# Hybrid encoder layer on eight cores: attention by 4 x 32 key tiles, gate projections moved between attention units

## The chip, the cores and the metric

One Trainium2 chip, eight cores. Each core runs the same program on its own quarter of one of the two sequences; no core talks to another. The metric is the device time of the slowest core in microseconds (us). Engines: TensorE (PE in the rows, PEld its weight loads), VectorE (DVE), ScalarE (ACT), GpSimd (POOL) and the queue engine SyncE (SP).

## The reference

One layer over `x` (2 x 8192 x 1024, float32). The tokens of a sequence are a grid of 128 rows and 64 columns.

```python
h = rms_norm(x, norm_mix)
q_a, k_a, v_a, q_b, k_b, v_b, g_a, g_b = split(h @ w_in)   # 512,512,512,512,128,128,1024,1024
q_a, k_a, q_b, k_b = (rms_norm per 64-wide head, with gains)
o_a = neighbourhood_attention(q_a, k_a, v_a, rpb)   # window of 8 rows x 16 columns, clamped at the edges, 8 heads
o_b = sliding_window_attention(q_b, k_b, v_b, sink, t5)    # +-128 tokens, 8 heads, 2 key heads
y = sigmoid(g_a) * (o_a @ w_branch_a) + sigmoid(g_b) * (o_b @ w_branch_b)
x = x + y @ w_out
h = rms_norm(x, norm_ffn)
x = x + (silu(h @ w_gate) * (h @ w_up)) @ w_down           # hidden width 2816
```

## The kernel before

A core owns 2048 tokens in 16 tiles of 128 (two grid rows each) and computes keys and values for 20 tiles, two more on either side. The order of every engine is the order in which the program is written; a helper `W` puts a wait on a semaphore in front of the next instruction of an engine.

Projection (`A_load` to `A_ttr`). For each tile: load, squares on ScalarE (L378), reciprocal root on GpSimd (L382, L385), scaling on VectorE (L394), eight transposes on PE (L405), a copy to `hT` (L410). Then `A_groups` runs up to nine column groups of `Win` against it (L438, eight 128x512 matmuls per group): query A, key A, value A, query B, key and value B, and four gate groups. A gate group goes through a sigmoid on ScalarE (L476) and is stored to a DRAM scratch `gts`. Query and key groups are copied (L450), squared (L456) and summed per head (L459); one GpSimd power over 26 columns (L488) serves the whole tile; `A_normalize` (L510) and `A_ttr` (L529) follow one tile later. The weights come in nine column pieces of `w_in` (L320), cast from float32 to bf16 by GpSimd's DMA.

Attention. Its tables of exp(bias) are loaded after the last projection group (L585 to L590) into space that `Win` held. 128 slots, five of kind A and three of kind B per tile: a slot is a pair of one query tile and one key tile for eight heads. `emit_S` runs eight score matmuls (L669), an exponential of 128x1024 on ScalarE (L674) and a multiply by the table on VectorE (L684); `emit_PV`, two slots behind, runs eight value matmuls of 65 columns (L702), the 65th being the sum. A finished tile is normalised (L711 to L724).

Branches and output projection, per tile (`B_otr`, `B_ymm`, `B_ytr`, `B_x2mm`, `B_norm`, `B_h2tr`): transposes of the attention output, branch products (L836, L839), gates read back from DRAM and multiplied (L847, L848, L852), transposes, the output product (L876), the residual add (L882), the second norm (L892, L894, L897, L902) and its transposes. GpSimd issues pieces of the gate and up weights of the FFN beside this (`issue_wg_prefetch`).

FFN: four passes over 512 tokens; a pass has 22 pairs of gate and up products (L989, L994), silu (L999), multiply (L1003), then the down products of four tiles (L1016) and the add (L1023). All FFN weights stay in SBUF; the last pieces are loaded when the stage before has ended (L942, L948).

## Time and profile before

| | |
|---|---|
| median of three runs | 1158.89 us (1158.58 to 1158.92) |
| span of the profiled execution, slowest core (core 5) | 1154.5 us |
| spans of the eight cores there | 1145.3 to 1154.5 us |
| PE busy | 1015.5 us (88%) |
| ScalarE busy | 436.0 us (38%) |
| VectorE busy | 408.5 us (35%) |
| GpSimd busy | 149.2 us (13%) |

Busy time is what an engine spent in instructions; a share over the whole span mixes stages with different limits, so the rows below go by stage. A group of instructions is given with its count, its busy time in all and the mean of one in ns; behind the bar stands the idle time of its engine ahead of the group and what ended it. A PE record's duration includes the way through the array, so the distance between starts is the better price of a matmul.

### The profile page before, as it was taken

The page shows a single profiled execution, that of the slowest core. Times are in us where ns is not written, and L with a number is a line of the kernel's source. Part 1 is how long each engine was busy: PE and PEld are TensorE (multiplying, and loading weights), DVE is VectorE, ACT ScalarE, POOL GpSimd, SP SyncE. Part 2 cuts the span into 40 slices and gives each one's busy share as a digit, 9 for nine tenths or more (in the row PEclk, how much of TensorE's full clock was granted, in tenths as well). Part 3 has the DMA queues.
Part 4 walks back from the last instruction along what each step waited for, and adds up shares of the span by engine and source line. Part 5 has one row for each costly group of instructions (what it writes and reads, how often), then busy time and mean ns, then how long its engine had stood idle before and what let it go on. Part 6 is the DMA issues. An engine that isn't in the chain of part 4 may idle for free.

```text
span 1154.5 us, 17781 instructions; the slowest of 8 cores (1145.3 to 1154.5 us)
## 1 busy us (share of the span) xinstructions
PE 1015.5 (88%) x6674; PEld 518.3 (45%) x6674; DVE 408.5 (35%) x639; ACT 436.0 (38%) x660; POOL 149.2 (13%) x151
## 2 busy tenths in 40 slices
PE   1479999999954878778988859999999999999998
PEld 0135455555433556554444424444444444444443
DVE  1114343344423777665666631111221111111211
ACT  2235566565536888982444331110111011101110
POOL 5312333323350000000111101000000000000000
PEclk9689999999975785658999989999999999999999
DMA  9982222221117820005999929903100310030002
GB/s 163 170 141 58 67 69 70 70 72 52 55 23 149 140 45 3 1 2 155 236 236 230 236 85 167 171 1 110 37 1 1 110 36 1 2 115 31 1 19 91
DMA packets 49219, 98.67 MB, mean 85 GB/s; under 512 B 4208, under 2 KB 29808, under 8 KB 48752
## 3 DMA queue, kind: packets, MB, share of 16 engines
q0 software_dynamic: 18048, 35.65, 19.8%
q1 hardware_dynamic: 31088, 61.88, 16.2%
q8 instruction: 55, 0.90, 0.3%
q14 instruction: 28, 0.23, 0.1%
HBM read 108.01 MB, written 25.17 MB: 115 GB/s over the span
## 4 chain that ended last, share of the span: by engine, by line
PE 70%; DMA 12%; DVE 5%; ACT 5%; issue 5%; POOL 1%; another core or an unknown queue 0%; DVEq 0%; SPq 0%; ACTq 0%; POOLq 0%
PE ps L438 21%; PE ps L989 13%; PE ps L994 13%; PE ps L1016 13%; DMA Win<-w_in 4%; ACT PR L674 4%; DMA gsh<-gts 3%; PE ps L876 2%; DMA out<-xt 2%; PE ps L702 2%; DVE PT L684 2%; PE ps L669 2%; PE ps L529 1%; DMA tabAsb<-tabA 1%; DVE xt L882 1%
## 5 line engine op out<-in xcount | busy, mean ns | idle before, releaser
L438 PE MATMUL ps<-Win,hT 128*128 128x512 bf16 (+1 forms) x1232 | 264.2, 376 | 29.5 <-DMA Win<-w_in 29.5
L438 PEld LDWEIGHTS ps<-Win,hT 128*128 128x128 bf16 x1232 | 121.6, 100 | 167.4 <-issue 44.4
L999 ACT ACTIVATE sgb<-ps 128x512 f32<-128x512 f32 x88 | 52.5, 597 | 361.2 <-PE ps L994 361.2
L989 PE MATMUL ps<-h2T,Wg 128*128 128x512 bf16 x704 | 168.0, 382 | 1.7 <-ACT h2T L914 1.7
L994 PE MATMUL ps<-h2T,Wu 128*128 128x512 bf16 x704 | 166.5, 379 | 0.0
L1016 PE MATMUL ps<-Wd,uT 128*128 128x512 bf16 x704 | 152.6, 379 | 0.0
L1003 DVE TENSOR_TENSOR uT<-ps,sgb 128x512 bf16<-128x512 f32 x88 | 60.9, 692 | 249.9 <-ACT sgb L999 249.9
L674 ACT ACTIVATE PR<-ps 128x1024 bf16<-128x1024 f32 x128 | 127.2, 1024 | 18.0 <-PE ps L669 15.7
L459 DVE TENSOR_REDUCE ssq<-sq 128x2 f32<-128x128 f32 (+1 forms) x70 | 40.8, 583 | 203.8 <-ACT sq L456 203.8
L989 PEld LDWEIGHTS ps<-h2T,Wg 128*128 128x128 bf16 x704 | 69.1, 98 | 85.8 <-issue 3.6
L994 PEld LDWEIGHTS ps<-h2T,Wu 128*128 128x128 bf16 x704 | 69.0, 98 | 83.6 <-issue 0.8
L1016 PEld LDWEIGHTS ps<-Wd,uT 128*128 128x128 bf16 x704 | 69.0, 98 | 83.0
L488 POOL TENSOR_TENSOR rstd<-rstd,mhalf 128x26 f32<-128x26 f32 x20 | 90.8, 4542 | 3.0
L684 DVE TENSOR_TENSOR PT<-PR,tabAsb 128x1024 bf16<-128x1024 bf16 x80 | 54.4, 689 | 37.3 <-ACT PR L674 32.7
L1023 DVE TENSOR_TENSOR x2t<-ps,x2t 128x1024 f32<-128x1024 f32 x16 | 19.6, 1225 | 131.8 <-PE ps L1016 131.8
L476 ACT ACTIVATE gsb<-ps 128x512 bf16<-128x512 f32 x64 | 38.2, 597 | 64.3 <-PE ps L438 64.3
L876 PE MATMUL ps<-Wout,yTb 128*128 128x512 bf16 x256 | 59.6, 387 | 0.0
L702 PE MATMUL ps<-VA,PT 128*128 128x65 bf16 x640 | 44.5, 228 | 15.8 <-DVE PT L684 14.2
L669 PE MATMUL ps<-QAT,KAT 64*128 64x128 bf16 x640 | 42.4, 271 | 14.9 <-ACT PR L674 13.3
L450 ACT ACTIVATE raw<-ps 128x128 f32<-128x128 f32 (+1 forms) x70 | 36.3, 518 | 50.6 <-PE ps L438 50.6
L702 PEld LDWEIGHTS ps<-VA,PT 128*128 128x128 bf16 x640 | 33.6, 118 | 31.1 <-issue 29.9
L836 PE MATMUL ps<-Wba,oTb 128*128 128x512 bf16 x128 | 33.8, 387 | 9.0 <-ACT oTb L824 9.0
(83 smaller groups left out, 823.3 us busy)
## 6 DMA issues: line engine op xcount, KB each, us to landing
xt<-xe SPq DMA_DIRECT2D x36, 512.0 KB, 5.0
Win<-w_in POOLq DMA_DIRECT2D x8, 1024.0 KB, 41.1
gts<-gsb SPq DMA_DIRECT2D x64, 128.0 KB, 1.7
gsh<-gts SPq DMA_DIRECT2D x32, 256.0 KB, 6.6
out<-xt SPq DMA_DIRECT2D x16, 512.0 KB, 6.0
x2t<-out SPq DMA_DIRECT2D x16, 512.0 KB, 3.7
out<-x2t SPq DMA_DIRECT2D x16, 512.0 KB, 2.7
Wg<-w_gate POOLq DMA_DIRECT2D x8, 704.0 KB, 8.6
```

What stands on the lines that cost most here:

```text
L438: ins = PE.matmul(pb[:, 0:w], lhsT=hT[b][:, c * 128:(c + 1) * 128], rhs=Win[:, c, a:bb], start=(c == 0), stop=(c == 7))
L488: tok_rstd[e] = ev_p.inc(POOL.tensor_tensor(out=rstd[par][:, 0:26], in0=rstd[par][:, 0:26], in1=mhalf[:, 0:26], op=ALU.pow))
L669: ins = PE.matmul(pS[:, cb * 128:(cb + 1) * 128], lhsT=lhsT, rhs=rhs, start=True, stop=True)
L674: tE = ev_exp.inc(ACT.activation(out=PR[n % 3][:], in_=pS, func=AF.Exp))
L684: tA = ev_add.inc(DVE.tensor_tensor(out=PT[n % 3][:], in0=PR[n % 3][:], in1=tb, op=ALU.mult))
L702: ins = PE.matmul(o_ap, lhsT=PT[n % 3][:, cb * 128:(cb + 1) * 128], rhs=rhs, start=(j == 0 and h % 4 == 0), stop=(j == nslot - 1 and h % 4 ...
L876: ins = PE.matmul(pX[:, c * 512:(c + 1) * 512], lhsT=yTb[b][:, k * 128:(k + 1) * 128], rhs=Wout[:, k, c * 512:(c + 1) * 512], start=(k == ...
L989: PE.matmul(pG, lhsT=Wg[:, c, j * 128:(j + 1) * 128], rhs=h2T[:, c, u * 512:(u + 1) * 512], start=(c == 0), stop=(c == 7))
L994: ins = PE.matmul(pU, lhsT=Wuj[:, c, jj * 128:(jj + 1) * 128], rhs=h2T[:, c, u * 512:(u + 1) * 512], start=(c == 0), stop=(c == 7))
L999: tsl = ev_silu.inc(ACT.activation(out=sgb[s][:], in_=pG, func=AF.Silu))
L1003: tu = ev_u.inc(DVE.tensor_tensor(out=uT[:, j, :], in0=pU, in1=sgb[s][:], op=ALU.mult))
L1016: ins = PE.matmul(pD[:, c * 512:(c + 1) * 512], lhsT=uT[:, j, i * 128:(i + 1) * 128], rhs=Wd[:, j, c * 512:(c + 1) * 512], start=(j == 0), ...
```

## The change

Tokens are permuted on the host so that a tile of 128 holds its two grid rows as eight blocks of 2 x 8. All weights are laid out on the host so that each piece is contiguous per partition.

Projection comes in two parts. First, for the 20 tiles in batches of four, the groups value A, key A and key/value B; then query A and query B for the 16 own tiles from a kept `hT` of all tokens. Each group has its own power on GpSimd over eight columns (two for key B). Value A goes to a DRAM scratch `vscr` and is read back as key tiles of 4 rows x 32 columns.

Attention A runs 80 units: two halves of the heads, four column blocks, ten key tiles. A unit has four score matmuls of up to 192 columns (queries of up to 12 rows x 16 columns), one exponential of up to 128x768, a multiply, and, for every second unit, sixteen value matmuls; its output is transposed and written over `QAT`. Gate groups (the weights are the stationary side, 512 tokens stream) stand between the units: tanh on ScalarE, scaling and shift on GpSimd, a store to `gts`. Attention B runs in 48 slots with two score matmuls of 512 columns; 24 slots stand with the remaining gates behind A, 24 between the steps of the next stage.

Branch products come out transposed: `emit_Y` makes both products for 128 output features x 512 tokens, VectorE multiplies with the gates, GpSimd adds into `yT`, and `emit_X` uses `yT` directly, a half tile at a time. The transposes of the attention output and of y are gone. FFN weights come in 22 gate/up and 22 down pieces as their space becomes free; the last thirteen gate/up pieces are issued behind the last branch product, the down pieces in the FFN's first pass.

```diff
-        if own:
-            glist = ["qA", "g0", "kA", "g1", "vA", "g2", "qB", "g3", "kvB"]
+    for e0 in range(0, NE, 4):
+        for gname in ("vA", "kA", "kvB"):
+            for e in range(e0, e0 + 4):
+                if gname != "kvB" or 1 <= e <= 18:
+                    steps.append((e, gname))
+    n1a = len(steps)
+    for gname in ("qA", "qB"):
+        for e in range(2, 18):
+            steps.append((e, gname))
...
-                tsg = ev_sq.inc(ACT.activation(out=gsb[s][:], in_=pb[:, 0:512], func=AF.Sigmoid))
+        tt_ = ev_th.inc(ACT.activation(out=th[i][:], in_=bank(bk), func=AF.Tanh, scale=0.5))
...
+        W("pool", tt_)
+        W("pool", sg_free[i])
...
+        ts = ev_sg.inc(POOL.tensor_scalar(out=sg[i][:], in0=th[i][:], scalar1=0.5, scalar2=0.5,
+                                          op0=ALU.mult, op1=ALU.add))
...
-        tp = ev_p.inc(POOL.tensor_scalar(out=rstd[par][:, 0:26], in0=ssq[par][:, 0:26],
+        tp = ev_p.inc(POOL.tensor_scalar(out=rstd[s4][:, 0:nh], in0=ssq[s4][:, 0:nh],
...
+    unitsA = [(hh, cb, kt) for hh in range(2) for cb in (0, 3, 1, 2) for kt in range(10)]
...
+        for pl in range(2):
+            p = 2 * hh + pl
+            for par in range(2):
+                hp = 64 * par
+                ins = PE.matmul(bank(b0 + par)[:, pl * nq:(pl + 1) * nq],
+                                lhsT=KAT[hp:hp + 64, p, kt * 256 + 4 * SPAN[cb]:kt * 256 + 4 * SPAN[cb] + 128],
+                                rhs=QAv[hp:hp + 64, p, 2 * q0:2 * q1 + 2, 32 * cb:32 * cb + 32],
+                                start=True, stop=True)
...
+        while gcount < NGA * (n + 1) // len(unitsA):
+            emit_gate(gcount)
+            gcount += 1
...
-            t1 = ev_cmb.inc(DVE.tensor_tensor(out=usb[c][:], in0=pa, in1=gsh[c][:, 0, :], op=ALU.mult))
...
-            t3 = ev_cmb.inc(DVE.tensor_tensor(out=ytok[b][:, c * 512:(c + 1) * 512], in0=pbk, in1=usb[c][:], op=ALU.add))
...
+        t1 = ev_cmb.inc(DVE.tensor_tensor(out=t1s[i][:], in0=bank(ba), in1=gl[k % 3][:, 0:512], op=ALU.mult))
...
+        tok_yT[(u, c)] = ev_ya.inc(POOL.tensor_tensor(out=yT[u % 2][:, c, :], in0=t1s[i][:], in1=t2s[i][:],
+                                                      op=ALU.add))
...
+        if s == ("Y", 3, 7):
+            W("pool", tok_ylast)
+            for j in range(9, 21):
+                issue_gu(j)
+            W("pool", tok_yT[(3, 7)])
+            issue_gu(21)
...
-        tkn = EV('wd%d' % k0).inc(POOL.dma_start(out=Wd[:, k0:k1, :], in_=w_down_v[:, k0:k1, :]), dma=True)
+        tok_wd[j] = EV("wd%d" % j).inc(POOL.dma_start(out=WD[j][:], in_=w_dn[j]), dma=True)
```

How instructions move is shown at three places. The first is PE in the projection, around one own tile before (`hb` is the scaled input, `qn` the normalised queries and keys, 13 transposes of them):

```order
L405 MATMUL ps<-ident,hb_70 128x128 x8
L438 MATMUL ps<-Win,hT_71 128x512 x64
L438 MATMUL ps<-Win,hT_71 128x256 x8
L529 MATMUL ps<-ident,qn_76 128x128 x13
L405 MATMUL ps<-ident,hb_69 128x128 x8
```

and in the middle of a batch of four tiles now:

```order
L391 MATMUL ps<-WvA,hT 128x512 x8
L391 MATMUL ps<-WkA,hT 128x512 x16
L370 MATMUL ps<-ident,hb_78 128x128 x8
L461 MATMUL ps<-ident,qn_89 128x128 x4
L391 MATMUL ps<-WkvB,hT 128x256 x8
```

The 64 wide matmuls of a tile have become 16, and the transposes of a key group stand three groups behind it instead of a tile.

The second is PE in attention, before (a score slot and a value slot in turn):

```order
L702 MATMUL ps<-VA,PT_94 128x65 x8
L669 MATMUL ps<-QAT,KAT 128x128 x8
L702 MATMUL ps<-VA,PT_95 128x65 x8
L669 MATMUL ps<-QBT,KBT 128x128 x8
L702 MATMUL ps<-VA,PT_93 128x65 x8
```

and now (L650 scores, L700 values, L726 transposes of an output, L752 a gate group):

```order
L726 MATMUL ps<-ident,ot_117 128x128 x2
L650 MATMUL ps<-QAT,KAT 128x192 x4
L752 MATMUL ps<-hT,wgr_75 128x512 x8
L700 MATMUL ps<-VA,PT_106 128x65 x4
L700 MATMUL ps<-VA,PT_101 128x65 x4
L700 MATMUL ps<-VA,PT_105 128x65 x4
L700 MATMUL ps<-VA,PT_102 128x65 x4
L752 MATMUL ps<-hT,wgr_76 128x512 x8
```

Eight wide gate matmuls have come between the score and value groups, 64 such blocks in all.

The third is VectorE in the branch stage, before (L882 the residual add, L902 the scaling of the second norm, L847 to L852 the gate products and their sum):

```order
L852 TENSOR_TENSOR ytok_103<-ps,usb_112 128x512
L882 TENSOR_TENSOR xt_0_100<-ps,xt_0_100 128x1024
L902 SCALAR_TENSOR_TENSOR h2b_104<-xt_0_100,rs_60,gvec 128x1024
L847 TENSOR_TENSOR usb_111<-ps,gsh_113 128x512
L848 TENSOR_TENSOR ps<-ps,gsh_113 128x512
```

and now (L1048 the add of a half tile, L1072 the scaling, L1015 and L1019 the gate products):

```order
L1015 TENSOR_TENSOR t1s_143<-ps,gl_148 128x512
L1019 TENSOR_TENSOR t2s_145<-ps,gl_148 128x512
L1048 TENSOR_TENSOR xt_1_137<-ps,xt_1_137 128x512
L1072 SCALAR_TENSOR_TENSOR h2b_139<-xt_1_137,rs_62,gvec 128x1024
L1015 TENSOR_TENSOR t1s_142<-ps,gl_146 128x512
L1019 TENSOR_TENSOR t2s_144<-ps,gl_146 128x512
```

The add is split in two, the sum of the two products has left VectorE, and the scaling still stands directly behind the add and ahead of the next products.

## Rows read from the trace of the kernel before

**Rows 1.** The page, TensorE's granted clock, tenths in 40 equal slices.

```profile
PEclk9689999999975785658999989999999999999999
```

**Rows 2.** Table by stretch: from:to us, length, busy (count) per engine, clock, DMA share, GB/s.

```profile
0.00:83.00 83.00, 35.21 (x162) 15.73 (x163) 12.08 (x21) 21.93 (x40) 24.99 (x30) 0.81 0.97 157
83.00:321.00 238.00, 238.00 (x1397) 123.38 (x1396) 94.71 (x165) 141.92 (x286) 81.78 (x61) 1.00 0.21 66
321.00:353.00 32.00, 13.40 (x78) 6.96 (x76) 6.68 (x14) 9.10 (x19) 15.50 (x7) 0.71 0.28 58
353.00:520.00 167.00, 128.83 (x2037) 93.14 (x2038) 113.50 (x208) 144.19 (x148) 3.45 (x5) 0.64 0.30 51
520.00:692.00 172.00, 142.18 (x894) 72.12 (x891) 101.03 (x128) 65.01 (x80) 19.34 (x44) 0.96 0.75 198
692.00:1154.50 462.50, 457.88 (x2112) 207.02 (x2112) 80.46 (x104) 53.83 (x89) 4.18 (x5) 0.99 0.22 56
```

Engines in this table: PE, PEld, DVE, ACT, POOL, in this order.

**Rows 3.** Timeline, first two groups: start us, length us, engine, line; idle before, releaser.

```profile
20.84 3.36 PE L438 MATMUL ps<-Win,hT 128*128 128x512 bf16 x8 [3.28 <-DMA Win<-w_in]
...
34.77 3.23 PE L438 MATMUL ps<-Win,hT 128*128 128x512 bf16 x8 [10.56 <-DMA Win<-w_in]
```

**Rows 4.** Chain that ended last: start us, length us, what.

```profile
82.99 14.69 PE ps L438 x72
98.85 14.69 PE ps L438 x72
...
770.46 37.99 PE ps L1016 x176
```

**Rows 5.** Groups of instructions, shapes kept apart, whole span.

```profile
L674 ACT ACTIVATE PR<-ps 128x1024 bf16<-128x1024 f32 x128 | 127.2, 1024 | 18.0 <-PE ps L669 15.7
L488 POOL TENSOR_TENSOR rstd<-rstd,mhalf 128x26 f32<-128x26 f32 x20 | 90.8, 4542 | 3.0
L684 DVE TENSOR_TENSOR PT<-PR,tabAsb 128x1024 bf16<-128x1024 bf16 x80 | 54.4, 689 | 37.3 <-ACT PR L674 32.7 <-PE ps L702 3.7
L476 ACT ACTIVATE gsb<-ps 128x512 bf16<-128x512 f32 x64 | 38.2, 597 | 64.3 <-PE ps L438 64.3
...
L847 DVE TENSOR_TENSOR usb<-ps,gsh 128x512 f32<-128x512 f32 x32 | 21.9, 685 | 16.0 <-PE ps L839 9.1 <-DMA gsh<-gts 6.9
...
L385 POOL TENSOR_TENSOR rsx<-rsx,mhalf 128x1 f32<-128x1 f32 x20 | 10.9, 547 | 3.0
...
L599 ACT ACT_TABLE_LOAD x1 | 1.3, 1283 | 0.0
```

**Rows 6.** Timeline of PE in attention, 384 to 385 us.

```profile
384.02 0.42 PE L702 MATMUL ps<-VA,PT 128*128 128x65 bf16 x8 [0.93 <-DVE PT L684]
384.37 0.41 PE L669 MATMUL ps<-QBT,KBT 64*128 64x128 bf16 x8
384.71 0.43 PE L702 MATMUL ps<-VA,PT 128*128 128x65 bf16 x8
```

**Rows 7.** Timeline of VectorE in the branch stage, one tile's add and scaling.

```profile
537.61 1.23 DVE L882 TENSOR_TENSOR xt<-ps,xt 128x1024 f32<-128x1024 f32 x1 [1.09 <-PE ps L876]
...
541.34 1.28 DVE L902 SCALAR_TENSOR_TENSOR h2b<-xt,rs,gvec 128x1024 bf16<-128x1024 f32 x1 [2.50 <-POOL rs L897]
```

**Rows 8.** A weight transfer (count, KB, us to landing), and GpSimd's issues of weights.

```profile
Wu<-w_up POOLq DMA_DIRECT2D x1, 2816.0 KB, 25.1
...
L320 POOL DMA_DIRECT2D Win<-w_in x9 | 8.1, 927 | 0.2 <-issue 0.2
```

**Rows 9.** Timeline: small GpSimd steps, one of them beside a VectorE operation.

```profile
12.74 1.28 DVE L394 SCALAR_TENSOR_TENSOR hb<-xt,rsx,gvec 128x1024 bf16<-128x1024 f32 x1 [9.69 <-POOL rsx L385]
12.89 1.18 POOL L382 TENSOR_SCALAR rsx<-ssqx 128x1 f32<-128x1 f32 x1 [0.32 <-ACT junk L378]
...
20.13 0.19 POOL L382 TENSOR_SCALAR rsx<-ssqx 128x1 f32<-128x1 f32 x1
...
320.96 0.23 POOL L485 TENSOR_SCALAR rstd<-ssq 128x26 f32<-128x26 f32 x1 [10.03 <-DVE ssq L459]
```

More of the change, by code:

```diff
@@ L25 @@
 TOTAL = SB_TOP - MYBASE
+_TILE_ORDER = np.arange(128).reshape(2, 8, 8).transpose(1, 0, 2).reshape(128)
 def _t5_bucket(rel):
@@ L115, in _build_tabB @@
+    return np.ascontiguousarray(out.reshape(128, 6 * HS))
+def _build_tabB(t5):
+    out = np.full((3, 128, 8, 128), NEG, dtype=np.float32)
+    k = _TILE_ORDER[:, None]
+    q = _TILE_ORDER[None, :]
     for jb in range(3):
@@ new lines, in build_program @@
+    steps = []
+    for e0 in range(0, NE, 4):
[7 more added lines that the diff above has]
+            steps.append((e, gname))
+    x_stat(0)
+    x_stat(1)
+    x_scale(0)
+    x_tr(0)
+    first_of = {e: steps.index((e, "vA")) for e in range(NE)}
+    recs = []
+    tab_it = table_steps()
@@ new lines, in build_program @@
+    N = len(steps)
+    for n in range(N, N + 3):
+        for q in pending:
+            if q[0] == n - 1 and q[1] is not None:
+                normalize(q[1])
+            if q[0] == n - 3 and q[1] is not None:
+                to_features(q[1])
+    for _ in tab_it:
+        pass
+    end_1a = [tok_grp[(19, "vA")], tok_grp[(19, "kA")], tok_grp[(18, "kvB")], tok_hT[NE - 1], tok_vst[-1],
+              tok_vst[-2], tok_vst[-3], tok_a4[NE - 1]]
+    end_qA = tok_grp[(17, "qA")]
+    end_qB = tok_grp[(17, "qB")]
@@ new lines, in flush_B @@
+    def flush_B(bo):
+        for rec in bq["ot"]:
+            emit_OTB(rec[1])
+        bq["ot"] = []
+        for k in bq["pv"]:
+            rec = emit_PVB(k, bo)
+            if rec is not None:
+                emit_OTB(rec)
+        bq["pv"] = []
+    W("dve", end_A)
+    NB2 = 24
+    g0 = gcount
+    for n in range(NB2):
+        step_B(n, 2 * (n % 2), 4)
+        if n < 9:
+            issue_stage3(n)
+        while gcount < g0 + (64 - g0) * (n + 1) // NB2:
+            emit_gate(gcount)
+            gcount += 1
@@ L878, in B_x2mm, with emit_X @@
+    def emit_X(t_, half):
+        u, i = t_ // 4, t_ % 4
+        b = t_ % 3
+        bk = next_bank()
+        W("pe", [tok_yT[(u, c)] for c in range(8)])
+        W("pe", bank_tok[bk])
+        W("pe", tok_wy["out"])
+        for k in range(8):
+            ins = PE.matmul(bank(bk), lhsT=yT[u % 2][:, k, i * 128:(i + 1) * 128],
+                            rhs=Wout[:, k, half * 512:(half + 1) * 512], start=(k == 0), stop=(k == 7))
         tx_ = ev_x2mm.inc(ins)
-        yT_free[b] = tx_
+        if i == 3 and half == 1:
+            yT_free[u % 2] = tx_
```

1536 lines of the change are left out of this document (819 added, 717 removed).

## Prediction, made before the changed kernel was run

> **What bounds the kernel now.** I read the page's slices first, then a table by stage, then for each stage the rows that show what ends its waits. The slices of TensorE's granted clock (PE in the rows) stand at 9 tenths in slices 4 to 11 and at 8 or 9 from slice 19 on; between, where attention runs, at 5 to 8 [rows 1]. The table [rows 2] gives six stretches of the 1154.5 us span:
> - 0 to 83, loading: PE works 35 of 83 us while the transfers run at 0.97. The first two weight pieces land at 20.8 and 34.8 [rows 3]; a wait, not work, sets this stretch.
> - 83 to 321, projection: PE is busy for all of it at clock 1.00. One token tile takes 98.85 - 82.99 = 15.86 us, 14.69 of them 72 weight matmuls [rows 4]. So a 128x512 matmul costs 14.69/68 = 0.216 (64 wide ones and 8 of half width), and the 21 transposes cost 1.17/21 = 0.056 each.
> - 321 to 353, changeover: PE works 13 of 32 us.
> - 353 to 520, attention: ScalarE works 144 of 167 us; the exponential of one 128x1024 slot is 1.02 us, 128 times [rows 5]. PE's clock averages 0.64, between its two levels.
> - 520 to 692, branches and output projection: PE works 142 of 172 us, transfers are at 0.75.
> - 692 to the end, FFN: PE works 458 of 462. A block of 176 matmuls takes 37.99 [rows 4], again 0.216 each.
>
> **Part by part.** The sum is made against the span. The median, 1158.9, lies 4.4 above the profiled span, and I add the same 4.4 at the end. Prices for ScalarE follow from two rows [rows 5]: 512 elements 0.60, 1024 elements 1.02, so 0.17 plus 0.083 per 100 elements.
>
> *Start, to the end of the first four tiles: 48 us.* The first three weight pieces keep their sizes, only their layout changes. I let them land as before, 20.8 and 34.8, the third, half as large, some 5 to 7 later. Four value groups at 3.36 (the first row of [rows 3]) end at 34, four key groups and four half-width ones end near 48. Lower bound 42 (pieces land earlier), upper 58 (other input tiles queue with them). Before, 83 us held three tiles.
>
> *Other 16 tiles of value and key projection: 90 us.* PE work of one tile is 16 x 0.216 + 8 x 0.108 + 13 x 0.056 = 5.05. ScalarE has two 1024 passes, three 512, three 128 and a read: 4.9, close behind. The chain to watch is GpSimd's reciprocal root: 26 columns 4.54, one column 0.55 [rows 5], so 0.16 per column and 1.67 for eight; with the step ahead of it 2.1 per key group. Four key groups stand in a row, 1.73 apart on PE, and PE's transposes come only three groups behind; by the fourth GpSimd is about 2.4 us late. So (4 x 5.05 + 2.4)/4 = 5.65 per tile. Bounds 5.05 (81) and 6.5 (104).
>
> *32 query groups: 69 us.* PE needs 1.73 + 0.22 = 1.95 a group, GpSimd 2.15: it sets the pace. Bounds 62 and 77. The 64 gate groups, 64 x 1.73 = 111 us of PE, are gone from here.
>
> *Changeover: 10 us,* against 32. Tables and value tiles are loaded during the query groups. What is left is the last group's chain (0.6 + 0.7 + 2.1 + 0.7 and a transpose, about 5) and the first gate weights: their issue stands behind GpSimd's last root, and PE stops in order at the first gate. Bounds 6 and 14.
>
> *Attention A, 80 units with 46 gates: 129 us.* ScalarE: 48 exponentials of 768 (0.81), 16 of 512 and 16 of 256 make 55 us; 46 tanh passes 27, 32 copies of 256 elements 12: 94 in all. PE: at full clock eight score matmuls take 0.34 and eight value matmuls 0.35 [rows 6], 0.044 each. Value matmuls: 512 x 0.044 = 23; scores: 320 with on average 154 columns, 17 (14 to 26, by whether the two row halves overlap); 64 transposes 4; gates 46 x 1.73 = 80. Sum 123, above ScalarE's 94, so PE becomes the bound. The waits of an in-order engine add 5%: 129. Bounds 121 and 150. VectorE's multiplies, by 0.69 for 1024 [rows 5], make 41 and the normalisations some 26; covered.
>
> *First half of attention B with 18 gates: 4 + 51 us.* The drain of A (exponential, multiply, value matmul, normalisation) costs about 4. PE: 24 x (0.30 + 0.35) + 31 + 2 = 49; the two wide score matmuls have no row, 0.22 if their halves overlap, 0.43 if not. ScalarE: 24 x 1.02 + 8 x 0.6 + 18 x 0.6 = 40. Bounds 48 and 60.
>
> *Branches, output projection and second half of B: 160 us.* PE needs 512 x 0.216 + 16 B work + 9 transposes = 135. VectorE counts here. Before, between the end of the residual add (537.61 + 1.23) and the scaling of the same tile (541.34) lie 2.5 us in which VectorE stands [rows 7]; the changed order puts the scaling ahead of the next products, so it stands again. Per tile with B: four products 2.76 (0.69 each, [rows 5]), two adds 1.38, the scaling 1.28, 2.7 B multiplies 1.84, a share of B's normalisation 1.1, together 8.4, plus 2.5 less one overlapped multiply: 10.2, against PE's 9.5. So: entry 5, eight steps without output projection 17, seven tiles x 10.2 = 71, B's end 3, five tiles without B x 8 = 40. Then the tail: thirteen weight DMAs are issued by GpSimd ahead of the reciprocal root of tile 11; an issue of 1 MB cost it 0.93 [rows 8], so up to 12 us stand before VectorE's scaling, and four more tiles follow at 1.38 + 2.5 + 1.28 = 5.1. PE has 17 us of work there; I take 24. Sum 160. Bounds 140 and 185.
>
> *FFN: 461 us.* Same 2112 matmuls, 456; the half-clock first block and the drain ahead of it go, the last store stays. Its weights now arrive during it: 13 pieces of 0.52 MB and 22 of 0.26 MB, 12.6 MB from the last branch product to the end of the first gate pass, 26 + 76 = 102 us. The large up-weight piece of before moved 2816 KB in 25.1 us [rows 8], 115 MB per ms, so 109 us; the window of its slices ran faster. I take no stall; bounds 0 and 15.
>
> Sum: 48 + 90 + 69 + 10 + 129 + 4 + 51 + 160 + 461 = 1022; **1026** with the 4.4. All lower bounds together give 967, all upper ones about 1138.
>
> Two prices stand only in the Trainium skill. "GPSIMD Engine Reference", section 3.1, has 769 ns for 512 elements of a one-input operation and 4497 ns for 2048 of a two-input add, and section 4.1 gives elementwise work to VectorE. By that estimate a gate's scaling and a branch sum cost GpSimd about 0.8 and 1.1 us, and the sum stays 1022.
>
> **Rivals.**
> - *Everything hides* (PE-bound in each stage): 967 to 990. For it: the projection of before ran 238 of 238 us. Against: three stages here have a second engine within 10% of PE. 12%.
> - *The in-order chains cost their upper bounds* in the projection and the branch stage: 1026 + 14 + 8 + 21 + 25 = 1094; range 1065 to 1115. For it: VectorE's 2.5 us stand is in the trace already. 13%.
> - *PE stays at 1.2 GHz in attention.* The stretch of before had 0.64 with small matmuls [rows 2]. Eight wide matmuls then cost 3.36 [rows 3] instead of 1.73: 64 x 1.63 = 104, and the small ones up to 832 x 0.044 = 37 more: 1130 to 1167, about no change. Against: the two stretches with wide matmuls have 1.00 and 0.96, and here 111 of 172 us of PE's work are wide. 5%, half of it for only a part of the time.
> - *GpSimd's scaling of the gates sets the pace: slower.* Each gate's 128x512 result passes GpSimd before its buffer is free. No row has this size. Rows [rows 9]: 26 columns 0.23, one column 0.19, so 1.0 by the slope; 4.5 if all of the 0.23 scaled. And a one-column step took 1.18 beside a VectorE operation with two SBUF operands, six times its 0.19. Attention with gates has 180/64 = 2.8 us per gate; above that GpSimd sets the pace, and above 180 + 133 = 313, or 4.9 per gate, the kernel is slower than before. At 5.7 it is 1026 + 185 = 1211. I take 1.2, near the slope. 6%.
> - *Tanh and exponential need a table load at each change.* A load is 1.28 [rows 5]. Two per gate put 46 x 2.56 = 118 on ScalarE in A (212 against 129) and 46 in B (86 against 51): 1026 + 83 + 35 = 1144. Before loads three times in all, each where another function first appears, and no row has tanh. 2%. By "ScalarE: Activation LUTs", section "Table sets: the hidden batching unit", both lie in one set and the cost is one load; no run here shows it yet.
>
> **How the numbers follow.** Forecast 62%, its own range 990 to 1065; the rivals 12, 13, 5, 6 and 2%. The range 970 to 1100 holds the forecast, most of the first rival and most of the second, about 8 in 10. Measurements of this kernel tell apart about 0.2%, 2 us. Faster: 62 + 12 + 13 + 2 + half of the clock's 5, about 0.91; within 0.2% the rest of that, 0.02; slower 0.07.
>
> **What would show it.** Right: the first matmul near 20 us; query groups 2.1 apart with GpSimd busy throughout; PE over 90% busy at clock 1.00 in attention with a gate every 2.8 us; a stand of VectorE behind each residual add; the FFN's first pass without a gap, starting near 560. Wrong: a scaling on GpSimd above 2.8 us, table loads in attention, clock near 0.5 there, or waits of PE for gate or down weights.

## The result

The changed kernel is slower: 1194.5 us (1194.1 to 1195.9), 1.029 times the kernel before, 95% interval 1.025 to 1.034. The forecast was 1026, range 970 to 1100, with 0.07 for slower. Executions in which the cores of one die run at a lower clock than the others are left out of every time here.

The span of the profiled execution is 1193.0 us. First the table by stretch of the changed kernel, columns as in [rows 2] (from:to us, length, busy and count for PE, PEld, DVE, ACT, POOL, then granted clock, DMA share, GB/s). The cuts are the end of the last group of the first four tiles; the first matmul of the query groups, of attention A, of attention B, of the branch products and of the output projection; the start of the last output product; and the first FFN matmul. Each is rounded to a full us.

```profile
0.00:67.00 67.00, 30.63 (x154) 16.62 (x157) 14.97 (x22) 23.78 (x39) 19.66 (x42) 0.87 0.77 173
67.00:210.00 143.00, 98.17 (x559) 55.16 (x566) 45.46 (x78) 61.90 (x134) 61.95 (x105) 0.84 0.27 68
210.00:281.00 71.00, 65.34 (x379) 30.62 (x384) 42.33 (x69) 47.26 (x77) 61.77 (x70) 0.98 0.27 76
281.00:412.00 131.00, 123.38 (x1241) 62.38 (x1261) 59.73 (x170) 81.97 (x156) 34.15 (x58) 0.96 0.34 75
412.00:496.00 84.00, 61.04 (x418) 26.85 (x423) 24.27 (x48) 39.02 (x53) 18.39 (x32) 0.86 0.46 93
496.00:537.00 41.00, 24.45 (x107) 9.23 (x108) 14.88 (x23) 5.12 (x5) 13.90 (x13) 0.79 0.78 186
537.00:711.00 174.00, 133.27 (x761) 60.85 (x775) 90.35 (x134) 51.56 (x68) 49.37 (x68) 0.86 0.46 131
711.00:727.00 16.00, 2.14 (x16) 0.95 (x14) 2.83 (x4) 2.15 (x4) 0.74 (x2) 0.71 1.01 188
727.00:1193.00 466.00, 457.01 (x2086) 207.99 (x2128) 81.73 (x105) 56.83 (x93) 12.47 (x24) 0.99 0.21 57
```

Read it by rows in which no engine is full. In 210 to 281, 281 to 412 and 727 to the end PE is busy 92 to 98% of the time at clock 0.96 or more. In 67 to 210 no engine passes 70%, in 412 to 496 none passes 73%, and the clock is at 0.84 and 0.86, a mean between its two levels of 1.2 and 2.4 GHz. What is lost there goes to waits, and to work at the lower clock. In 711 to 727 PE works 2 of 16 us, while the transfers run at 1.01. The page's row of the granted clock, in 40 slices, shows the same places:

```profile
PEclk9878888997999988878887987999999999999999
```

Against [rows 1] the low clock of the old attention is gone; slices 2 to 7 (projection), 10 (changeover) and, but for slice 23, 15 to 25 (attention B and branches) are low instead.

| part | forecast | changed kernel | kernel of experiment 10 (below) |
|---|---|---|---|
| start and key/value projection | 48 + 90 = 138 | 209.7 | 161.8 |
| query groups | 69 | 71.5 | 71.7 |
| changeover and attention A | 10 + 129 = 139 | 131.2 | 129.5 |
| drain and first half of B | 4 + 51 = 55 | 83.3 | 56.2 |
| branches, output, second half of B | 160 | 231.3 | 174.4 |
| FFN | 461 | 466.0 | 465.4 |
| sum | 1022 | 1193.0 | 1058.9 |

The cuts are the same places, not rounded; the last column is the kernel of experiment 10. Of the 171 us that the forecast lacked, 72 lie in the projection, 28 in the first half of B, 71 in the branch stage; the other parts cancel.

### The profile page after: what moved, and what is told of

Its sections match the earlier page's. It is cut to its first block, busy times and chain, and to the rows that moved or that the text cites. A ratio compares the mean times of both kernels' runs of the same rounds, so it can differ in the third digit from the quotient of the medians.

```text
span 1193.0 us, 17086 instructions; the slowest of 8 cores (1184.2 to 1193.0 us)
## 1 busy us (share of the span) xinstructions
PE 995.4 (83%) x5704; PEld 470.7 (39%) x5810; DVE 376.5 (32%) x648; ACT 369.6 (31%) x626; POOL 272.4 (23%) x411
## 3 DMA queue, kind: packets, MB, share of 16 engines
q0 software_dynamic: 10944, 33.17, 16.8%
## 4 chain that ended last, share of the span: by engine, by line
PE 66%; issue 9%; POOL 7%; DMA 7%; DVE 6%; ACT 5%; DVEq 0%; SPq 0%; POOLq 0%; ACTq 0%; another core or an unknown queue 0%
PE ps L1193 13%; PE ps L1196 13%; PE ps L1221 13%; PE ps L752 9%; PE ps L391 5%; POOL rstd L436 5%; PE ps L1040 3%; DMA xt<-xe 3%; DMA gl<-gts 2%; PE ps L1002 2%; PE ps L1007 2%; ACT PRb L797 2%; DVE hb L360 2%; PE ps L370 1%; PE ps L650 1%
## 5 line engine op out<-in xcount | busy, mean ns | idle before, releaser
L1193 PE MATMUL ps<-hT,WGU 128*128 128x512 bf16 x689 | 166.5, 382 | 14.7 <-DVE xt L1048 13.9
L1196 PE MATMUL ps<-hT,WGU 128*128 128x512 bf16 x691 | 165.7, 380 | 0.7
L1221 PE MATMUL ps<-WD,uT 128*128 128x512 bf16 x690 | 151.9, 379 | 0.7
L752 PE MATMUL ps<-hT,wgr 128*128 128x512 bf16 x484 | 126.2, 403 | 6.3 <-DMA wgr<-w_gt 3.8
L1193 PEld LDWEIGHTS ps<-hT,WGU 128*128 128x128 bf16 x704 | 69.1, 98 | 97.9 <-issue 16.0
L436 POOL TENSOR_TENSOR rstd<-rstd,mhalf 128x8 f32<-128x8 f32 (+1 forms) x70 | 101.1, 1444 | 11.0 <-POOL rstd L432 1.0
L1196 PEld LDWEIGHTS ps<-hT,WGU 128*128 128x128 bf16 x704 | 69.1, 98 | 83.8 <-issue 1.3
L1221 PEld LDWEIGHTS ps<-WD,uT 128*128 128x128 bf16 x704 | 68.8, 98 | 83.1
L370 PE MATMUL ps<-ident,hb 128*128 128x128 bf16 x160 | 17.4, 275 | 77.8 <-DVE hb L360 76.6
L797 ACT ACTIVATE PRb<-ps 128x1024 bf16<-128x1024 f32 x48 | 48.5, 1020 | 81.9 <-PE ps L791 81.7
L752 PEld LDWEIGHTS ps<-hT,wgr 128*128 128x128 bf16 x512 | 47.8, 102 | 58.8 <-issue 17.6
L1040 PE MATMUL ps<-Wout,yT 128*128 128x512 bf16 x247 | 65.4, 411 | 2.6 <-ACT PRb L797 1.1
L1025 POOL TENSOR_TENSOR yT<-t1s,t2s 128x512 bf16<-128x512 f32 x32 | 42.4, 1326 | 99.0 <-DVE t2s L1019 99.0
L1228 DVE TENSOR_TENSOR x2t<-ps,x2t 128x1024 f32<-128x1024 f32 x16 | 19.6, 1224 | 131.8 <-PE ps L1221 131.8
L802 DVE TENSOR_TENSOR PTb<-PRb,tabBsb 128x1024 bf16<-128x1024 bf16 x48 | 38.0, 791 | 72.4 <-ACT PRb L797 72.4
```

What stands on the lines that cost most here:

```text
L436: tr_ = ev_p.inc(POOL.tensor_tensor(out=rstd[s4][:, 0:nh], in0=rstd[s4][:, 0:nh], in1=mhalf[:, 0:nh], op=ALU.pow))
L752: ins = PE.matmul(bank(bk), lhsT=wgr[q % 4][:, c, :], rhs=hT[:, c, u * 512:(u + 1) * 512], start=(c == 0), stop=(c == 7))
L797: tE = ev_exp.inc(ACT.activation(out=PRb[n % 2][:], in_=bank(b0, 2), func=AF.Exp))
L1025: tok_yT[(u, c)] = ev_ya.inc(POOL.tensor_tensor(out=yT[u % 2][:, c, :], in0=t1s[i][:], in1=t2s[i][:], op=ALU.add))
L1040: ins = PE.matmul(bank(bk), lhsT=yT[u % 2][:, k, i * 128:(i + 1) * 128], rhs=Wout[:, k, half * 512:(half + 1) * 512], start=(k == 0), stop ...
L1193: PE.matmul(pG, lhsT=WGU[j][:, 0, c, :], rhs=hT[:, c, u * 512:(u + 1) * 512], start=(c == 0), stop=(c == 7))
```

## Where the time is lost

**Projection.** The groups of instructions, whole span (busy us, mean ns | idle ahead of it and what ended it): the transposes of the x tiles, eight for each of the 20, waited 76.6 us in sum for the scaled tile. Of that, 17.2 are the program's first wait, for the first tile; the others wait 59.4.

```profile
L370 PE MATMUL ps<-ident,hb 128*128 128x128 bf16 x160 | 17.4, 275 | 77.8 <-DVE hb L360 76.6 <-ACT hTh L376 1.3
```

One such wait in the timeline (start, length, engine, line; in brackets the idle time before it and the releaser, that is, what ended the wait):

```profile
103.12 1.64 POOL L436 TENSOR_TENSOR rstd<-rstd,mhalf 128x8 f32<-128x8 f32 x1
...
104.93 0.69 DVE L445 TENSOR_TENSOR qn<-ps,rstd 128x512 bf16<-128x512 f32 x1 [1.59 <-POOL rstd L436]
...
105.54 1.27 DVE L360 SCALAR_TENSOR_TENSOR hb<-xt,rsx,gvec 128x1024 bf16<-128x1024 f32 x1
107.06 1.01 PE L370 MATMUL ps<-ident,hb 128*128 128x128 bf16 x8 [4.73 <-DVE hb L360]
```

The tile's own reciprocal root was ready at 98.3 by the same timeline. Its scaling stands in VectorE's queue behind a normalisation that waits for GpSimd's power until 104.8, and PE, in order, already stands at the transposes: 4.73 us.

**Attention B.** One tile's end in the first half, timeline without weight loads:

```profile
442.45 0.42 PE L815 MATMUL ps<-VB,PTb 128*128 128x65 bf16 x8
442.70 1.89 PE L752 MATMUL ps<-hT,wgr 128*128 128x512 bf16 x8
...
444.03 0.69 DVE L802 TENSOR_TENSOR PTb<-PRb,tabBsb 128x1024 bf16<-128x1024 bf16 x1 [3.02 <-ACT PRb L797]
...
444.64 0.16 DVE L826 TENSOR_TENSOR rdenB<-ps,sinkexp 128x8 f32<-128x8 f32 x1
...
445.27 0.69 DVE L834 TENSOR_TENSOR otb<-ps,rdenB 128x512 bf16<-128x512 f32 x1 [0.17 <-DVE rdenB L830]
446.11 0.38 PE L846 MATMUL ps<-ident,otb 128*128 128x128 bf16 x4 [1.19 <-DVE otb L834]
...
446.59 0.60 ACT L850 ACTIVATE QBT<-ps 128x512 bf16<-128x512 bf16 x1 [0.33 <-PE ps L846]
447.58 0.41 PE L815 MATMUL ps<-VB,PTb 128*128 128x65 bf16 x8 [1.09 <-ACT QBT L850]
447.83 3.30 PE L752 MATMUL ps<-hT,wgr 128*128 128x512 bf16 x8
```

The waits of all sixteen tiles, in the groups:

```profile
L815 PE MATMUL ps<-VB,PTb 128*128 128x65 bf16 x384 | 22.3, 209 | 24.6 <-ACT QBT L850 14.7 <-DVE PTb L802 9.9
...
L846 PE MATMUL ps<-ident,otb 128*128 128x128 bf16 x64 | 6.7, 231 | 24.4 <-DVE otb L834 24.4
```

The last value product of a tile ends at 442.9. Its normalisation starts only at 444.6, since it stands in VectorE's queue behind the multiply of a later slot (L802), which waits 3.02 us for its exponential. The transposes wait for the normalisation, and the next tile's first value product waits for their evacuation (L850), since the transposes lie in the accumulator's own banks (a bank is a part of the memory that matmuls write to; B's accumulator takes two). Right behind the two waits a gate group takes 3.30 us, the one ahead of them 1.89.

**Branch stage, its beginning.** VectorE's timeline; the six 512 KB FFN pieces issued before it (each 1 MB of float32 in DRAM) stand ahead of the gate tiles.

```profile
504.64 0.69 DVE L1015 TENSOR_TENSOR t1s<-ps,gl 128x512 f32<-128x512 f32 x1 [10.66 <-DMA gl<-gts]
...
523.11 0.69 DVE L1015 TENSOR_TENSOR t1s<-ps,gl 128x512 f32<-128x512 f32 x1 [9.55 <-DMA gl<-gts]
```

**Branch stage, its end.** Timeline; thirteen pieces are issued by GpSimd, then tile 11's norm. The last x tile's load is issued only at 713.70, since it shares its buffer with tile 12 (`t_ % 3` in the kernel), and takes some 11.7 us to land, where the median of these loads is 4.6.

```profile
689.21 6.99 POOL L902 DMA_DIRECT2D WGU<-w_gu  x13
...
697.34 1.28 DVE L1072 SCALAR_TENSOR_TENSOR h2b<-xt,rs,gvec 128x1024 bf16<-128x1024 f32 x1 [7.72 <-POOL rs L1062]
...
702.34 1.28 DVE L1072 SCALAR_TENSOR_TENSOR h2b<-xt,rs,gvec 128x1024 bf16<-128x1024 f32 x1 [2.52 <-POOL rs L1062]
...
713.70 0.33 SPq L989 DMA_DIRECT2D xt<-xe  x1
...
725.48 1.29 DVE L1048 TENSOR_TENSOR xt<-ps,xt 128x512 f32<-128x512 f32 x2 [10.41 <-DMA xt<-xe]
...
727.02 1.44 PE L1193 MATMUL ps<-hT,WGU 128*128 128x512 bf16 x3 [13.88 <-DVE xt L1048]
```

## The experiments

**1. x one tile ahead.** Theory: PE, in order, waits for a scaling sent in the same step.

```diff
-        x_scale(nonlocal_e)
         x_tr(nonlocal_e)
...
+        if nonlocal_e + 2 < NE:
+            x_stat(nonlocal_e + 2)
         if nonlocal_e + 1 < NE:
-            x_stat(nonlocal_e + 1)
+            x_scale(nonlocal_e + 1)
```

> One part of the changed kernel alone is altered: in the value/key projection the x tile is prepared one tile ahead. When the transposes of tile e are sent, the square of tile e+2 and the scaling of tile e+1 are sent with them; in the changed kernel the scaling and the transposes of the same tile are sent together, and the next square only after them. Theory T1 (the projection is slow because each tile's scaling, transposes, evacuation and next square form one serial chain, and TensorE loses its clock in the waits): the 150 us from 48 to 198 fall to 95 to 110, the whole to about 1145 us (1135 to 1155), and the wait of the transposes for the scaled tile (77.8 us in sum) falls under 20. Rival R1 (the projection is held by what feeds or follows it, the x loads or GpSimd's power, with the low clock a result of that): the wait changes its name, the whole stays between 1180 and 1195.

Measured: 1145.6 us, 0.988 of the kernel before (0.981 to 0.994). The query groups start at 162.3 and no longer at 209.7. The same row in this kernel:

```profile
L370 PE MATMUL ps<-ident,hb 128*128 128x128 bf16 x160 | 14.7, 245 | 28.3 <-DVE hb L360 25.5 <-ACT hT L376 1.5 <-ACT hTh L376 1.3
```

The wait fell by 49.5, and the time by 49: the projection's main loss is shown. It stayed above the 20 expected, but 17.0 of the 25.5 us that are left are the program's first wait, which this edit doesn't touch. The rival, that transfers or GpSimd's power hold the pace, falls for this part of it. But the wait of another step grew, that of the group transposes for the normalised group (L461), from 7.4 to 24.4.

**2. B's transposes in the ring's bank** (the ring is the set of banks that gate groups and branch products use in turn), and sent behind the next tile's first value product.

```diff
-            pT = bankbf(bo + r // 2)[:, 528 + (r % 2) * 128:528 + (r % 2) * 128 + 128]
+            pT = bankbf(bk)[:, r * 128:(r + 1) * 128]
...
-        bank_tok[bo] = bank_tok[bo + 1] = te
+        bank_tok[bk] = te
...
```

> One part of the changed kernel alone is altered: the transposes of a finished tile of the second attention go to the next bank of the gate or branch ring and no longer into the accumulator's own two banks, and they are sent behind the next tile's first value product. Theory T2 (each of the 16 tiles stands because the next tile's value product must wait for normalise, transposes and their evacuation out of the one accumulator): 424 to 494 falls from 70 to 55-60, the tiles of 545 to 645 from some 16.5 us to 13-14, the whole by 25 to 45 us to 1150-1170. Rival R2 (the stand is the exponential and the ordering on ScalarE and VectorE, and TensorE's lower clock; the evacuation only ends last by a little): at most 10 us, 1185 to 1195.

Measured: 1160.7 us, 1.000 of the kernel before (0.998 to 1.002), a gain of 34. B's first half takes 68.2 where it took 83.3, the branch stage 213.0 where it took 231.3. The time is in the expected range. The first half stayed above the 55 to 60; a tile of the branch stage (from one tile's first output product to the next one's, mean of the first seven) takes 13.0 where it took 15.8, as expected.

**3. The first six FFN pieces later**, one every third step of the branch stage.

```diff
-    issue_gu(0)
-    issue_gu(1)
     W("pool", sg_free)
-    for j in range(2, 6):
-        issue_gu(j)
...
+        if i >= 8 and i % 3 == 2 and (i - 8) // 3 < 6:
+            issue_gu((i - 8) // 3)
```

> One part of the changed kernel alone is altered: the first six 1 MB pieces of the FFN weights are no longer issued between the gates and the first branch products, but one every third position from the ninth position of the branch stage on. Theory T3a (they stand in front of the branch stage's gate and x tiles, which took 13.8 us to land instead of 3.3): the stretch from 494 to 525 shortens by 10 to 15 us and the whole to 1180-1185. Rival R3a (the gate tiles wait for the last gates' own stores, or the same megabytes collide with the x tiles a little later): within 4 us of 1195.

Measured: 1172.5 us, 1.010 (1.006 to 1.015), a gain of 22, more than expected. The first unit of branch products (first branch matmul to first output matmul) takes 21.3 instead of 40.9. The transfers of the gate tiles over 494 to 530 of the changed kernel, from the view of that tile, and over 490 to 530 of this one:

```profile
DMA to landing us min/median/max: 2.5/10.5/17.2
```

```profile
DMA to landing us min/median/max: 2.4/3.5/5.8
```

The gate tiles did not wait for the last gates' stores; they waited behind the weights.

**4. The stage's end.** x tiles 13 and 14 get buffers that attention B has left, 15 that of tile 10; the thirteen pieces are issued two per step.

```diff
+    def xb(t_):
+        return {13: 3, 14: 4, 15: 1}.get(t_, t_ % 3)
...
-        b = t_ % 3
+        b = xb(t_)
...
-            for j in range(9, 21):
-                issue_gu(j)
...
+        if i >= 55 and (i - 55) * 2 + 9 < NFC:
+            for j in range((i - 55) * 2 + 9, min((i - 55) * 2 + 11, NFC)):
+                issue_gu(j)
```

> One part of the changed kernel alone is altered: the end of the branch stage. x tiles 13 and 14 get two buffers of their own and are loaded when the second attention has ended, tile 15 takes the place of tile 10; and the thirteen FFN pieces that were issued in one go behind the last branch product are issued two at a time at the following positions. Theory T3b (the 37 us from 690 to 727 hold some 13 us in which the last x tile waits for the store of an earlier tile and its own load, both behind 13 MB of weights, and some 6 us of GpSimd's issues): the whole falls by 12 to 18 us to 1177-1183. Rival R3b (the transfers themselves are the bound there, so what is won at 727 comes back as waits for weights inside the FFN): within 4 us of 1195, with idle of TensorE behind WGU or WD in the FFN.

Measured: 1177.9 us, 1.016 (1.011 to 1.021), a gain of 17. From the last output product to the first FFN matmul it takes 5.3 us instead of 15.8. The FFN takes 467: what is won ahead of it does not come back as a wait for weights.

**5. All four edits in one kernel.**

> The four edits of the runs before in one kernel: x one tile ahead, the second attention's transposes in the ring's bank, the first six FFN pieces spread over the branch stage, its end with x buffers of its own and the thirteen pieces spread. They gave 48, 33, 22 and 16 us alone. Theory (four separate causes in four stretches, added one to another): 1195 less 119, 1070 to 1085. Rival (the causes share something, the transfers or TensorE's clock, and what one gives back the others had counted too; or the FFN's weights arrive too late once the work ahead of it is shorter): 1095 to 1120, with waits for weights in the FFN.

Measured: 1073.2 us (1072.2 and 1074.1). The single gains, 49 + 34 + 22 + 17 = 122, leave 1072.5. They add, so the four causes are separate.

**6. Only the scaling earlier**, by one group of matmuls where experiment 1 has a whole tile. Which link of the projection counts?

```diff
-        x_scale(nonlocal_e)
+        if nonlocal_e not in tok_a4:
+            x_scale(nonlocal_e)
...
+        if n < n1a and st["x"] < NE and n % 3 == 1 and st["x"] not in tok_a4:
+            x_scale(st["x"])
```

> One statement of the changed kernel alone is moved: in the value/key projection the scaling of the next x tile is sent to VectorE one step (one group of matmuls) ahead of its transposes; the square still follows the transposes of the tile before. Theory T1a (what costs is that TensorE, in order, waits for a scaling that has only just been queued, behind a normalisation that waits for GpSimd's power; the rest of the chain had time enough): most of the 48 us that the full lookahead gave, 1150 to 1165, and the transposes' wait for the scaled tile falls from 77.8 to under 35. Rival T1b (the whole loop, transposes, evacuation, square, power, scaling, is the limit, so that moving one link changes little): 1180 to 1195.

Measured: 1163.5 us, 1.002 (1.000 to 1.004): 31 of the 49. The transposes' wait is 58.4 by its row, more than expected:

```profile
L370 PE MATMUL ps<-ident,hb 128*128 128x128 bf16 x160 | 16.0, 260 | 58.4 <-DVE hb L360 57.2 <-ACT hTh L376 1.3
```

The time is as T1a has it, the wait is not: it fell by 19 and the time by 31. Most of what the wait lacks is PE's own work: up to the first query group PE is busy for 119.5 us at clock 0.88, where it was 128.5 at 0.85. So the place of the scaling in VectorE's queue is the larger part of the 49. That the later square costs the rest is not shown, since most of the waits that are left have the old cause: the scaling stands behind a normalisation that waits for GpSimd. Here the tile's own root is ready at 91.1, and one group ahead was not enough:

```profile
93.33 0.69 DVE L445 TENSOR_TENSOR qn<-ps,rstd 128x512 bf16<-128x512 f32 x1 [2.39 <-POOL rstd L436]
...
93.94 1.27 DVE L360 SCALAR_TENSOR_TENSOR hb<-xt,rsx,gvec 128x1024 bf16<-128x1024 f32 x1
...
95.47 1.01 PE L370 MATMUL ps<-ident,hb 128*128 128x128 bf16 x8 [4.75 <-DVE hb L360]
```

At one place (75.97, a wait of 5.06) two tiles are sent in one step, and the second one's scaling is not moved at all.

**7. Only the bank, not the order** of experiment 2. Against that kernel:

```diff
         emit_SB(n, b0, end_A)
+        for rec in [x for x in bq["ot"] if x[0] <= n]:
+            emit_OTB(rec[1])
...
         for k in [x for x in bq["pv"] if x + 2 <= n]:
             rec = emit_PVB(k, bo)
...
-        for rec in [x for x in bq["ot"] if x[0] <= n]:
-            emit_OTB(rec[1])
...
```

> Half of the edit of the second experiment: the second attention's transposes go to the ring's bank, but are still sent ahead of the next tile's first value product. Theory T2a (the evacuation out of the accumulator ends last at the next value product, 1 us of ScalarE after the transposes): about a third to a half of the 33 us, 1175 to 1185, and the transposes still wait for the normalised tile. Rival T2b (the bank is all: 1160 to 1165, the order is nothing); rival T2c (the order is all, the wait for the normalised tile is what stands: 1190 to 1195).

Measured: 1160.1 us, 0.998 (0.995 to 1.001), the same as experiment 2. I had expected half. The rows of the value products and of the transposes, here and in experiment 2:

```profile
L815 PE MATMUL ps<-VB,PTb 128*128 128x65 bf16 x384 | 20.2, 197 | 3.1 <-DVE PTb L802 3.1
L852 PE MATMUL ps<-ident,otb 128*128 128x128 bf16 x64 | 6.7, 233 | 25.8 <-DVE otb L834 25.8
```

```profile
L815 PE MATMUL ps<-VB,PTb 128*128 128x65 bf16 x384 | 19.9, 195 | 25.7 <-DVE otb L834 22.7 <-DVE PTb L802 3.0
...
L852 PE MATMUL ps<-ident,otb 128*128 128x128 bf16 x64 | 6.9, 235 | 3.4 <-DVE otb L834 3.4
```

The same 26 us for the normalised tile stand at whichever of the two comes first. So the gain of both comes from the bank alone: the wait for the evacuation, 14.7 by the row above, is gone, and so is most of the wait for the multiply (9.9, now 3.1). All waits of the two rows together fell from 49.0 to 28.9. The time fell by more, since PE's own work became shorter too: from B's start to the FFN it is busy for 204.5 us where it was 220.5.

**8. The gain vector earlier**, behind the first x tile, on the kernel of experiment 5.

```diff
-    for e in range(2):
-        x_load(e)
+    x_load(0)
     tok_gvec = EV("gv").inc(SP.dma_start(out=gvec[:], in_=gmix.partition_broadcast(128)), dma=True)
-    for e in range(2, 4):
+    for e in range(1, 4):
         x_load(e)
```

> The kernel with the four edits, and the norm's gain vector (512 KB on 128 partitions) is loaded behind the first x tile and no longer behind the second. Theory (the first scaling, at 15.7 us, waits for the gain alone): the first value product goes from 20 to 16-18 us and the whole from 1073 to 1068-1072. Rival (the first weights, or GpSimd's power of the first tile, end at nearly the same time): no change, 1072 to 1075.

Measured: 1073.5 us (1070.5 to 1077.4). No difference: the first transposes are sent at 9.9 instead of 16.8, but the second x tile now lands later, its square starts at 14.9, and its transposes (18.8) stand ahead of the first value product in PE's order, at 19.6. The theory falls.

**9. Only the buffers of experiment 4.** Against that kernel:

```diff
-        if i >= 55 and (i - 55) * 2 + 9 < NFC:
-            for j in range((i - 55) * 2 + 9, min((i - 55) * 2 + 11, NFC)):
+            for j in range(9, 21):
                 issue_gu(j)
...
+            issue_gu(21)
```

> Half of the edit of the fourth experiment: the last x tiles have buffers of their own, but the thirteen weight pieces are again issued in one go behind the last branch product. Theory (of the end's 37 us the wait for the last x tile's store and load is some 11 to 13, GpSimd's issues some 4): most of the 15.7 us, 1181 to 1185. Rival (the issues in front of GpSimd's power and the transfers that start all at once are the larger part): 1187 to 1193.

Measured: 1183.0 us (1180.8 to 1189.5), 1.019 (1.014 to 1.024): by the whole time 11 or 12 of the 17, though the runs lie 9 us apart. The stage itself says more. From the first branch product to the FFN it takes 216.2 us; it took 231.3 in the changed kernel and takes 214.1 in experiment 4, and the last gap is 5.3 as there. So by the stage the buffers bring 15 of the 17; the projection, which the edit does not touch, was 6 us longer in the profiled execution (216.1 against 209.7). The late load is the larger part, as expected.

**10. B's value product and normalisation ahead of the new score product**, on the kernel of experiment 8.

```diff
     def step_B(n, b0, bo):
-        emit_SB(n, b0, end_A)
         for k in [x for x in bq["pv"] if x + 2 <= n]:
             rec = emit_PVB(k, bo)
...
+        emit_SB(n, b0, end_A)
```

> The kernel of the eighth experiment (the four edits and the earlier gain vector), and in each step of the second attention the value product of the step before last, with a finished tile's normalisation, is sent ahead of the new step's score product and no longer behind it. Theory T2d (the 22 to 26 us for which TensorE waits for the normalised tile, at the transposes or at the next value product, come from VectorE's queue: the normalisation stands behind the multiplication of a slot whose exponential has only begun): this wait falls under 8 us and the whole by 8 to 20 us, to 1052-1064. Rival (the chain of value product, sum, reciprocal and product is itself as long as the room that it has, or the score product's delay makes the exponential late): within 4 us of 1072.

Measured: 1058.4 us (1057.3 to 1060.0), 0.913 (0.911 to 0.915), a gain of 15, nearly all of it in B's first half: 56.2 us, where the kernel of experiment 8 has 70.3. The wait for the normalised tile, 22.4 + 3.4 in experiment 8, is halved; it is not under 8 as expected:

```profile
L818 PE MATMUL ps<-VB,PTb 128*128 128x65 bf16 x384 | 19.6, 194 | 13.6 <-DVE otb L837 9.6 <-DVE PTb L805 3.7 <-issue 0.3
...
L855 PE MATMUL ps<-ident,otb 128*128 128x128 bf16 x64 | 6.5, 226 | 3.4 <-DVE otb L837 3.4
```

The rows by stretch of this kernel that answer to 67 to 210 and 412 to 496 above:

```profile
58.00:162.00 104.00, 86.62 (x565) 49.36 (x566) 42.98 (x76) 59.84 (x130) 62.67 (x105) 0.93 0.50 106
...
363.00:419.00 56.00, 49.60 (x417) 25.03 (x416) 24.59 (x48) 38.90 (x52) 16.95 (x29) 1.00 0.70 136
```

The same matmuls (565 against 559 recorded, 417 against 418) keep PE busy for 86.6 us where they took 98.2, and for 49.6 where they took 61.0. Between PE's waits its own work had become longer; over the whole program ahead of the FFN it is 502 us against 538. So of the 134 us that lie between the two spans some 36 are longer busy time of PE with the same matmuls and not its waits: this is why gains above exceed the waits that the rows name.

**11. and 12. What is left of the projection.** Both on the kernel of experiment 10: transposes four groups behind their group instead of three; and tile by tile instead of blocks of four key groups (experiment 11 first).

```diff
-            if q[0] == n - 3 and q[1] is not None:
+            if q[0] == n - 4 and q[1] is not None:
                 to_features(q[1])
...
```

```diff
...
+        if e0:
+            blk.sort(key=lambda s_: s_[0])
...
```

> The kernel of the tenth experiment, and in the projection the transposes of a normalised group follow four groups behind it and no longer three. Theory (of the projection's 140 us that remain some 20 are TensorE's wait for the normalised group, which waits for GpSimd's power: 46 us of power in 112, in bursts behind the key groups): the wait falls under 8 us and the whole by 6 to 14 us. Rival (GpSimd's power is itself what the key groups' pace goes by in their blocks, or the three buffers of the normalised group then hold back the normalisation): within 3 us of the tenth.

> The kernel of the tenth experiment, and from the fifth x tile on the projection goes tile by tile (value A, key A, key and value B of a tile) and no longer in blocks of four tiles of one kind. Theory (the 22 us by which the projection still exceeds the forecast are bursts of GpSimd's power, four key groups of 1.9 us of TensorE each behind one another against 2.1 us of GpSimd and more: spread over the tile's 6 us they no longer meet): TensorE's wait for the normalised group, 24 us, falls under 8 and the whole by 8 to 16 us, to 1042-1050. Rival (the bursts even out inside a block, and the transfers of the query weights and the x tiles, 88% of the engines from 48 to 100, set the pace): within 4 us of 1058.

Measured: 1057.4 (1054.2 to 1058.5) and 1054.7 (1053.5 to 1055.2), against 1058.4. Both stay in the range of their rival: no difference that can be told from none for the first, 4 us for the second. These 4 are not safe either: beside experiment 12 the kernel before took 1167.0, beside experiments 10 and 11 it took 1159.7, so that the ratio gives experiment 12 more than the times do. The wait for the normalised group was 24.2 in experiment 10 and is 21.2 and 22.4. First the row of experiment 11, then that of 12:

```profile
L461 PE MATMUL ps<-ident,qn 128*128 128x128 bf16 x226 | 25.2, 227 | 21.3 <-DVE qn L445 21.2
```

```profile
L461 PE MATMUL ps<-ident,qn 128*128 128x128 bf16 x226 | 24.9, 224 | 23.3 <-DVE qn L445 22.4 <-ACT QAT L481 0.3
```

So GpSimd's bursts are not shown to be the cause of what is left there, and no run here tests the transfers, which the second rival names instead. Experiment 12 is the fastest kernel here, 0.902 of the one before (0.894 to 0.910).

## Why the prediction was wrong, step by step

- **Start, 48: 67.** The first value product came at 20.30 as said. Then PE waits for the scaling of tiles three to seven (3.5, 1.4, 4.9, 3.2 and 4.6 us), to which the sum gave nothing; with the lookahead the start takes 58.7, at the upper bound of 58.
- **Other 16 tiles, 90: 142.5.** This step failed. The sum named "the chain to watch" as GpSimd's power alone and gave the tile 5.65; the tile took 8.9. The changed kernel sends a tile's scaling and its transposes in the same step, with nothing between them, and PE waits 3 to 5 us at most tiles. That stood in the kernel, and the price stood in the rows: 1.28 for the scaling [rows 9], 1.67 worked out for the power in front of it. With the lookahead 104, the upper bound.
- **Query groups, 69: 71.5.** Right, and by the step named: GpSimd starts a power every 2.07 us without a gap. The groups of powers, eight and two columns:

```profile
L436 POOL TENSOR_TENSOR rstd<-rstd,mhalf 128x8 f32<-128x8 f32 x52 | 85.3, 1640 | 8.4 <-POOL rstd L432 1.0
...
L436 POOL TENSOR_TENSOR rstd<-rstd,mhalf 128x2 f32<-128x2 f32 x18 | 15.8, 879 | 2.7
```

  1.67 was worked out from [rows 5], 1.64 measured.
- **Changeover and attention A, 139: 131.2.** Right, somewhat better: PE is busy 123 of 131 us at 0.96. The first gate does wait for its weights, 3.8 us.
- **First half of B, 4 + 51: 83.3.** The sum had PE's 49 us of work, 2 more and the drain. That work is right (49.6 in experiment 10 at clock 1.00). The step that failed is that it took the tiles as independent. One accumulator serves all sixteen and its transposes lie in it (15 us, experiment 2), and a finished tile's normalisation stands in VectorE's queue behind the next slot's multiply (14 us, experiment 10).
- **Branches, 160: 231.3.** Three terms of it failed. The entry and the first products, 5 + 17, took 40.9, behind FFN pieces whose issue the prediction had not looked at. A tile with B, 10.2, took 15.8 in the mean (one runs from 610.5 to 627.4), and seven of them 111 for 71, the largest miss here. VectorE's 2.5 us stand is there as in [rows 7] (2.52 above, at a later tile), but B's accumulator came on top: without its transposes (experiment 2) a tile takes 13.0. The other 2.8 stay open. The tail, 24, took 38: the stand behind GpSimd's issues was foreseen (7.72 above, of 12 allowed); the last x tile's load, late for its buffer and behind 13 weights, was not. Tiles without B took 8.5 against 8.
- **FFN, 461: 466.** Right: no wait for weights.

The rivals. *In-order chains at their upper bounds* was the right kind, with a price too small by 100 us, since it knew only the chains that the forecast had found. (Its 1094 counts attention A's upper bound, 21, and leaves out the start's, 10, though it speaks of the projection and the branch stage.) *GpSimd's scaling* gave the other side its chance, with the wrong mechanism. *Table loads* did not come. *Everything hides* failed with the waits. *PE stays at 1.2 GHz in attention* did not come in A (clock 0.96); in B's first half the clock fell part of the way, to 0.86. The groups that decide on the scaling and the tables (the table loads in their only two rows):

```profile
L767 POOL TENSOR_SCALAR sg<-th 128x512 bf16<-128x512 f32 x64 | 39.6, 618 | 160.6 <-ACT th L761 160.6
```

```profile
L347 ACT ACT_TABLE_LOAD x1 | 1.3, 1283 | 5.9 <-DMA xt<-xe 5.9
L1201 ACT ACT_TABLE_LOAD x1 | 1.3, 1283 | 4.8 <-PE ps L1196 4.8
```

A scaling took 618 ns, far under 2.8 us. For the tables, the Trainium skill ("ScalarE: Activation LUTs", "Table sets: the hidden batching unit") has tanh and exponential in one set, and the trace agrees: two loads in the whole program, none in attention.

Of the signs of being wrong that the prediction named, none came but one wait of 3.8 us for gate weights: they belong to the rivals, and none asks whether a wait is missing from the sum. Of the signs of being right, the start of the FFN near 560 failed plainly: it started at 727. Its upper bounds, added again with the 4.4, make at most 1132 and not 1138; both lie under the result.

So the redesign does what the forecast priced by work: experiments that change only the order, a bank, buffers and the time of transfers bring it to 1054.7, above the forecast by 29. What is left lies in the projection (20 us above the forecast in that kernel) and the branch stage (11); attention A is 9 below it. The cause of what is left is open.

## What to carry to other kernels

When code is laid out anew, go through each engine's in-order queue and ask of every wait whether its releaser was sent at least one step earlier and what stands ahead of it on its engine. Ask the same of the transfers: what was issued just ahead of a small load that is needed soon. And count the buffers between a product and its last reader: one accumulator for a chain of three engines (TensorE, VectorE, ScalarE) makes a loop. No sum of busy times shows such waits: in its sums the forecast had PE 84% busy or more in the 16 tiles, in B and in the branch stage, while in the trace two stretches (67 to 210 and 412 to 496) have no engine over 73%.
